# Eight stores of the convolution map issued by the scalar engine instead of the sync engine

### What does this kernel compute?

```python
h = h + mixer_i(rms_norm(h))                  # attention, then s5_mixer
# s5_mixer: x_t = abar * x_(t-1) + bbar u_t ; y = Re(C x) + d_skip * h
# hierarchical_moe, hn = rms_norm(h, norm_ffn[i]):
for e in range(32):
    hid = silu(hn @ w_gate[e]) * (hn @ w_up[e])       # 1024 x 256 each
    out = out + gates[:, e:e+1] * (hid @ w_down[e])   # 256 x 1024
h = h + out
```

### Which lines change?

The eight stores of `lags` leave the sync engine's program, where they stood between turn 4's up and down loads, and stand in ScalarE's, behind its half of the copy. The wait for the finished map goes with them. Sources, destinations and the semaphore that they raise are the same.

```diff
--- before.py
+++ after.py
@@ -609,11 +609,6 @@
                         gate_up(layer, expert[at], at[1], 1, second_full[at[1]], rows)
                     for at in behind_ups:
                         load_gate(at, expert[at])
-                    if (layer, turn) == (0, 4):
-                        sp.wait_ge(lags_ready, 1)
-                        for l in range(Q):
-                            rows = bass.AP(tensor=lag_dram.tensor, offset=(ZROWS + GC * l) * D, ap=[[JP * GC, 2 * BLK], [D, GC], [1, JP * GC]])
-                            sp.dma_start(rows, lags[:, l].rearrange("p s c -> p (s c)")).then_inc(lags_stored, 16)
                     if (layer, turn) == (0, 1):
                         for s, place in down_next.items():
                             sp.dma_start(place, wd[:, bass.ds(expert[2, s], 1), :].rearrange("p o n -> p (o n)")).then_inc(fore_full, 16)
@@ -1222,6 +1217,10 @@
                 act.wait_ge(lags_done, LAGS_DONE)
                 nc.scalar.copy(lags[:, :, JP // 2:, :].rearrange("p l s c -> p s l c"),
                                ps[:, HTB, :].rearrange("p (s l c) -> p s l c", l=Q, c=GC)).then_inc(lags_taken, 1)
+                act.wait_ge(lags_ready, 1)
+                for l in range(Q):
+                    act.dma_start(bass.AP(tensor=lag_dram.tensor, offset=(ZROWS + GC * l) * D, ap=[[JP * GC, 2 * BLK], [D, GC], [1, JP * GC]]),
+                                  lags[:, l].rearrange("p s c -> p (s c)")).then_inc(lags_stored, 16)
 
             def moe_act(p, after):
                 S = p.S
```

### What did one profiled run look like?

One profiled execution on the slowest core, in us unless ns is written; L12 is line 12 of the kernel. 1 busy time (PEld: TensorE's weight loads), 2 busy tenths in 40 slices (PEclk: granted clock), 3 DMA queues, 4 the chain that ended last, 5 costly groups with the idle time before them and its releaser, 6 DMA issues.

```text
span 675.7 us, 13084 instructions
## 1 busy us (share of the span) xinstructions
PE 573.5 (85%) x5415; PEld 380.2 (56%) x5415; DVE 236.7 (35%) x526; ACT 139.0 (21%) x312; POOL 187.4 (28%) x222
## 2 busy tenths in 40 slices
PE   8999999999896779878668879999998499749673
PEld 6887787887463555555344644457564156426331
DVE  3224425156237024102122899578103004102013
ACT  3111214233121012111112221023221103102013
POOL 1000040171899978168960000040000000000001
PEclk9999999999999899988979999999999689969898
DMA  9997996897998999999999967997899999999994
GB/s 304 344 356 127 333 339 185 278 411 251 390 408 338 422 420 377 419 372 421 420 396 384 355 225 294 419 426 289 329 423 424 422 422 424 419 422 426 411 391 115
DMA packets 91731, 242.11 MB, mean 358 GB/s; under 512 B 28612, under 2 KB 62756, under 8 KB 69268
## 3 DMA queue, kind: packets, MB, share of 16 engines
q1 hardware_dynamic: 90692, 239.53, 92.9%
q0 software_dynamic: 576, 1.12, 0.5%
q10 hardware_dynamic: 400, 0.57, 0.4%
HBM read 239.15 MB, written 2.06 MB: 357 GB/s over the span
## 4 chain that ended last, share of the span: by engine, by line
PE 62%; DMA 19%; DVE 7%; SPq 5%; issue 2%; ACT 2%; POOL 1%; DVEq 0%; POOLq 0%; ACTq 0%
DMA ring<-in_moe_w_up 16%; PE ps L2378 13%; PE ps L2060 8%; PE ps L2716 7%; PE ps L2207 5%; PE ps L2063 4%; PE ps L2120 4%; PE ps L2418 4%; PE ps L2469 2%; PE ps L2203 2%; DMA ring<-in_moe_w_gate 2%; SPq L539 2%; SPq L616 1%; SPq L550 1%; DMA ring<-in_moe_w_down 1%
## 5 line engine op out<-in xcount | busy, mean ns | idle before, releaser
L2378 PE MATMUL ps<-ring,xg 128*32 128x256 f32 x1536 | 115.2, 428 | 44.1 <-DMA ring<-in_moe_w_up 32.9
L2378 PEld LDWEIGHTS ps<-ring,xg 128*32 128x32 f32 x1536 | 63.7, 123 | 86.5 <-issue 66.0
L2418 PE MATMUL ps<-ring,hidT 128*32 128x512 f32 x440 | 55.5, 595 | 11.2 <-DMA ring<-in_moe_w_down 4.4
L1699 DVE SCALAR_TENSOR_TENSOR y_split<-ps,gslot,y_split 128x512 fp32r<-128x512 f32 x30 | 21.2, 747 | 114.9 <-ACT y_split L1268 108.3
L2060 PE MATMUL ps<-xnT,ring 128*128 128x256 f32 x256 | 57.7, 381 | 1.0 <-ACT xnT L1124 1.0
L1694 DVE TENSOR_TENSOR hid<-sg,ps 128x256 f32<-128x256 f32 (+1 forms) x18 | 7.2, 400 | 141.7 <-ACT sg L1240 130.6
L2060 PEld LDWEIGHTS ps<-xnT,ring 128*128 128x128 f32 x256 | 47.8, 190 | 8.6 <-ACT xnT L1124 1.2
L1078 POOL TENSOR_TENSOR xh<-x,normw 128x1024 f32<-128x1024 f32 x1 | 2.4, 2370 | 168.7 <-DVE x L1689 168.7
L2207 PE MATMUL ps<-pick,xn 128*128 128x256 f32 x192 | 44.0, 382 | 0.0
L2469 PE MATMUL ps<-y_split,pickT 128*128 128x512 f32 x120 | 34.4, 428 | 10.5 <-issue 5.5
L2207 PEld LDWEIGHTS ps<-pick,xn 128*128 128x128 f32 x192 | 35.7, 190 | 6.2 <-issue 1.6
(11 more groups left out here) (433 smaller groups left out, 961.2 us busy)
## 6 DMA issues: line engine op xcount, KB each, us to landing
ring<-in_moe_w_up SPq DMA_DIRECT2D x56, 1024.0 KB, 15.7
ring<-in_moe_w_down SPq DMA_DIRECT2D x51, 1024.0 KB, 14.2
ring<-in_moe_w_gate SPq DMA_DIRECT2D x38, 1024.0 KB, 12.2
ring<-in_attn_w_qkv SPq DMA_DIRECT2D x10, 1024.0 KB, 11.9
ahead_gu<-in_moe_w_gate SPq DMA_DIRECT2D x8, 1024.0 KB, 16.1
ring<-in_ssm_w_out SPq DMA_DIRECT2D x16, 512.0 KB, 8.8
ahead_gu_next<-in_moe_w_gate SPq DMA_DIRECT2D x7, 1024.0 KB, 23.2
ring<-in_moe_w_gate SPq DMA_DIRECT2D x10, 512.0 KB, 7.6
```

Source lines behind the costliest of these rows:

```text
L1699: return V.scalar_tensor_tensor(out=y_split[:, 1, cols], in0=ps[:, DNB + half, :], scalar=p.gslot[:, r:r + 1], in1=y_split[:, 0, cols], op ...
L2378: ins = mm(ps[CAP * h:CAP * (h + 1), GUB, F * half:F * (half + 1)], p.xg[:, c, CAP * (ROUND * r + h):CAP * (ROUND * r + h + 1)], w, start= ...
L2418: ins = mm(ps[CAP * h:CAP * (h + 1), DNB + b, :], hidT[:, r, j, CAP * h:CAP * (h + 1)], w, start=(j == 0), stop=(j == FT - 1), tile_positi ...
```

### How fast was the old version?

| what | value |
|---|---|
| median of 3 runs | 680.49 us (677.48 to 682.46) |
| the profiled execution's own time | 677.48 us |
| its span in the profile | 675.7 us |
| granted TensorE clock, mean of the span | 0.955 |
| busy: TensorE, its weight load, VectorE, ScalarE, GpSimd | 85%, 56%, 35%, 21%, 28% |
| bytes moved by DMA | 242.11 MB, mean 358 GB/s |

### What was predicted before the run?

Layer 0's expert turns were taken as bound by the weight stream, TensorE waiting for ring loads. Filling the hole gave 680.5 - 2.1, about 678.4 us, with ScalarE's delay hidden; range 674.5 to 682.5, chance 0.89 within 1%.

### Did it help?

New time over old: 1.040, so slower.

| | before | with the change |
|---|---|---|
| median | 679.08 us (4 runs, 677.48 to 682.46) | 706.29 us (4 runs, 705.9 to 708.56) |
| the profiled execution's own time | 677.48 us | 711.45 us |
| its span | 675.7 us | 709.7 us |
| granted TensorE clock, mean of the span | 0.955 | 0.922 |
| busy: TensorE, its weight load, VectorE, ScalarE, GpSimd | 85%, 56%, 35%, 21%, 28% | 82%, 54%, 33%, 20%, 26% |

The change makes the kernel slower by 4.0%: the ratio of the times is 1.040, with a 95% interval of 1.0351 to 1.0452. The profiled execution with the change is some 5 us above its median, and was already 3.7 us behind in turn 4, ahead of the change (the silu of L1239/L1240 starts at 273.08 us against 269.36 before). At the copy of the map it was 1.8 us behind (278.77 against 276.98), as TensorE stood idle for 1.56 us amid the map's products in the kernel before and not in this one.

A forecast was written before the change was run, and what follows sets the result against it.

The forecast's parts named there:

- a hole of about 2.1 us behind the stores: Layer 0, turn 4, 286 to 292 us: stream shortfall of about 0.89 MB; downs issued about 7 us earlier should fill it.
- Eight issues of 612 ns hold ScalarE for 4.9 us: Turn 4, from 278.0 us: ScalarE's eviction slips from 280.41 to about 282.9 us, the combine behind it by 2.5 us.
- the long issue: The 4667 ns issue among the stores, read as the sync engine's ring being full, while ScalarE's is empty.
- a short hold: Turn 4: the combine's 2.5 us delay is hidden, as TensorE idles 4.14 us ahead of its up product at 290.54.
- The stores share the engines with the up loads: Turn 4: 0.5 MB of stores beside the up loads, which may land about 1 us later, without adding bytes.
- The adverse way that was named: Turn 4: ScalarE held 10.43 us, evicts at 288.5, combine ends near 294; about 684 us if unabsorbed; no chance of its own.

### Why was the prediction wrong?

The forecast was 678.4 us with a range up to 682.5; the kernel took 706.29 us, 4.0% more than before. The main cause is that the eight stores landed about 45 us after their first issue instead of 15 us, and GpSimd's table work, which waits for them, came on the path. With the stores put behind ScalarE's evictions, so that the combine was on time and the landing as late, the loss was 4.55%; with the landing made harmless by a buffer of its own for the map, it was 1.9%; with both it was 0.5%; and with the same bytes in 4 KB rows it was none (0.9997).

What the prediction said, step by step:

- The weight stream has a hole of about 2.1 us behind the stores, and earlier down loads fill it. Plausible in its place, but it never reached the end: with the map in a buffer of its own and the stores behind the evictions, the 50 us from 276 us moved at 422 GB/s instead of 405, worth 2.0 us, and at the copy of the last table in layer 0 that kernel was 0.7 us ahead of the one before although it had been 1.05 us behind in turn 4, 1.7 us gained. Part of this may not be the change's: at the copy of the map it was already 0.8 us ahead, as TensorE's idle 1.56 us amid the map's products wasn't in its profile. The end doesn't show the gain (ratio 1.0054). No more than about 2 us was to be had there in any case, as GpSimd's last table piece ended at 347.29 us in the kernel before, 2.05 us ahead of the gate products beside it (349.34), and is the chain in the kernel with both waits removed; and in the profiles of this kernel and of the one with long rows, layer 1's router took 2.0 and 2.3 us longer, with the granted clock at 0.50, its lower level of 1.2 GHz, in part of it.
- Eight issues of 612 ns hold ScalarE for 4.9 us, since the long issue was due to the sync engine's full queue and ScalarE's was empty. Wrong: they held it for 17.02 us. The first five issues took 0.59 to 1.18 us each, the last three 3.71, 4.62 and 4.64 us. The last two match the pace of draining: a store has 128 pieces, and 128 at 27.2 per us are 4.7 us. We read this as a queue that had room for five stores and then let an issue end only as pieces passed. So the eviction came at 296.95 us, and TensorE waited 11.99 us for the combine, where before it had waited 4.14 us for the up loads. What the step says of a short hold held: with the stores in 4 KB rows the issues took 4.59 us, the combine waited 1.20 us, and the kernel lost nothing.
- The stores share the engines with the up loads, which costs about 1 us and adds no bytes. This is the step that failed, together with the one below, which was left out of the sum. It counts in bytes what was held up by the number of packets. The bytes are 0.5 MB, 1.2 us of the stream, and were no burden to the loads (417 to 426 GB/s with the stores in between). But the stores are 1088 packets, and beside a full second queue they pass at 27 per us: 40 us. With the other queue nearly empty the same packets passed at 273 per us.
- Nothing was said of who waits for the stores, so a late landing was put at no cost. The trace of before told it: GpSimd waits 19.1 us for them, ahead of four table pieces of 13 us; there was 1.28 us of room between the first and the second, and the last ended 2.05 us ahead of the products beside it. So the late landing, 325.08 instead of 293.07 us, went nearly whole into the end of the stage: the last full combine of layer 0 moved from 352.55 to 383.20 us.

The adverse way that was named, ScalarE held for 10.43 us and a kernel of 684 us, has a real mechanism, but neither its hold nor its price was met. Held for 18.15 us with nobody waiting for the landing, the kernel lost 1.9%. Held for 9.62 us, in the kernel whose stream was held until the stores had landed, ScalarE evicted at 288.04 us and the combine started at 290.34, nearly as in that scenario, and the kernel took 681.20 us (ratio 1.0015). Nor do the two delays add up. The hold makes turn 5's down products late, and GpSimd's second table piece waits for them: with the hold alone it started at 318.07 us. In the changed kernel those products ended at 319.41 us, but the first piece ended only at 338.21, so the late landing hides the hold, which is why removing the hold alone brought nothing.

The Trainium skill, DMA: Bandwidth & Descriptors, section Queues, rings and completion order, says that each DMA engine goes round robin between the queues that have work, a whole packet of several descriptors at a time. This trace agrees in that both queues moved in the same 5 us, with the turns not shared out by bytes: 280 pieces with 2.03 MB of the one queue, 136 pieces with 0.07 MB of the other. The packets that the trace counts are single pieces, so how many of them make a turn no run here shows. The Trainium skill's first page, Trainium Kernel Development and Optimization, section Key Constraints, says that DMAs issued from several engines interleave on the same DMA engines, and that issuing from several saves only the sequencer's issue time. The first half holds here. Of the second, the sync engine's 10.43 us were saved, but ScalarE paid 17.02 us for them, and the move changed more than issue time: the landing went from 15 to 45 us after the first issue.

What stays open: with both waits removed the kernel is 0.5% slower than before (1.0054, interval 1.0015 to 1.0094), about 3.7 us by the ratio and 2.2 us between the medians, of which the 2.0 us of the router's clock can be a part; whether that clock falls in every run isn't settled.

### What carries over to other kernels?

Before a transfer moves to another engine's queue, count its packets and look at what the other queue holds: here small pieces beside a deep queue of large ones passed at 27 per us, against 273 with the other queue nearly empty, so the time to land followed from the number of pieces, however few the bytes. The rate isn't a constant to carry over: in the kernel with 4 KB rows, half of whose packets were 4 KB, it was 40 to 46 per us. Then look up in the trace who waits for it and how much room that engine has behind its wait. And the engine that issues can be held at the same pace, here for 17 us, so it should be one with no eviction due.

### What did the runs show of the hardware that was not expected?

- With both queues full, the 16 engines together passed 280 packets of 7 to 8 KB and 136 of 512 B or less in 5 us, at 419 GB/s. The small ones took 4.4% of the engines' time.
- The time of an issue is not a property of the DMA: a store of 64 KB in 512 B pieces took from 0.57 to 4.94 us to issue, and one in 4 KB rows 0.32 to 1.26 us.
- A wait added to the changed kernel took it from 1.040 to 1.0015 of the kernel before: with the weight stream held until the stores had landed, they did so at 292.78 instead of 325.08 us, and the hole made in the stream cost less than the lateness had.
